# The last pair's eight combined pieces: from GpSimd's queue to VectorE's, in a two-block transformer kernel

## Chip, cores and metric

The kernel runs on one core of a Trainium2 chip. The metric is the device time of one execution in microseconds (us); the median of several runs is compared. All arithmetic is in float32.

## What is computed

Two blocks run one after the other on a sequence of 2048 tokens of width 1024. Only the second block is touched. Cut to what matters, it is:

```python
proj = rms_norm(h, norm_w) @ w_in
u_f, g_f, q, k, v, g_a = split(proj)
f = fft2(u_f, axes=(1, 3)).real ; f = einsum(f, w_fourier)
y_f = f * silu(g_f)
for c in three dilated configurations:
    o_c, lse_c = dilated_window_attention(q, k, v, ...)
alpha = softmax(stack(lses), axis=0)
o = sum(alpha * stack(outs), axis=0)
y_a = o * silu(g_a)
h = h + concat([y_f, y_a]) @ w_out
```

The change concerns the two lines with `alpha` and `o`, and the product with `silu(g_a)`, for the last of four head pairs.

## The kernel before

**Stages.** The first block is followed by `dilated_attention` (four head pairs with three configurations each), `fourier` (the stage of the change) and `project_second` (the last projection). TensorE (PE) has most of the work in all of them. Every engine has its own queue, written out by hand, and works it off in order; semaphores join the queues. SyncE (SP) starts all the DMA transfers of this stage, each in its place in its queue.

**The combine.** When a pair's attention is done, its 128x2048 output is combined from three configurations in 8 pieces of 256 columns (`PIECES`, `NQ`). For each piece SP fetches 256 KB of the other two outputs and 128 KB of gate rows (`fetch_rows`, L2526, L2527) and two transfers of 192 KB of weights `alpha` (`fetch_alpha`, L2535). GpSimd's `combine` (L2586 to L2593) does five instructions: one product of 128x512, one product of 128x256, two additions of 128x256 and one product of 128x256 with the gate, which increments `mixed`. SP stores the piece when `mixed` says so (`keep_piece`, L2545). The last pair has four buffers for the pieces, which lie in tiles (`trig`, `co`) that the Fourier stage needs later. So `fetch_rows` for piece m (m of 4 or more) waits until piece m - 4 is combined, and `fetch_trig` waits for all of them. For pairs 0 to 2 this takes place in the attention stage, for the last pair inside `fourier`.

**The Fourier stage.** It has ND = 2 rounds d. A round has four steps f = 4d + v, v = 0 to 3, and each step forms one 2x2 block product out of seven products (Strassen-Winograd). One product is 8 PE instructions of 128x512. PE takes them in this order:

```python
ORDER = (1, 2, 4, 6, 5, 7, 3)
```

I write product (f, i) for product i of step f. Two steps share one set of weights: `load(n, i)` (L3471) fetches four quarters `raw` of 256 KB each, and GpSimd's `make(n, i)` (L3554) forms four combinations of them. Product (2, 1) reads quarter 0 as it comes. Product (2, 2) needs `make(N0 + 1, 1)` and `make(N0 + 1, 2)`, thus quarters 0, 1 and 3. Between products (2, 1) and (2, 2) stands `weigh_channels` (L3633, 8 small matmuls). ScalarE copies products 1 and 4 out (`hold`), VectorE adds the other five (`add`, L3819) and GpSimd does two additions for each step (`join(f, 1)` L3565, `join(f, 2)` L3568). In the even steps VectorE also forms new input sums (`change`, L3791 to L3796), and ahead of steps 2 and 3 it folds the sequence (`fold`, L3832 to L3840, 12 instructions), which waits for `join(1, 2)`. After the steps come the transform's matmuls (`coefficients`, `transform`).

**Who waits for whom.** A product may start when the bank it writes was emptied four products earlier. Product (f, 7) thus waits for `add(f, 2)`, and product (f, 3) for the copy of product 4. SP's queue in this stage before the change, behind the first four pieces and the constants: piece 4, keep 0, piece 5, keep 1, quarter 0, piece 6, keep 2, piece 7, keep 3, quarter 3, keep 4, quarter 2, keeps 5 to 7, the transform's tables, the quarters of the next two steps. GpSimd's queue: `join(0, 2)`, pieces 0 to 2, `join(1, 1)`, piece 3, make 1, `join(1, 2)`, piece 4, makes 2 and 3, piece 5, make 4, pieces 6 and 7, and on with step 2.

Of the kernel before, what the change touches and what calls it, by code (L numbers as in the profile page):

```python
# [8 lines left out]
ALU = mybir.AluOpType  # L9
# [21 lines left out]
PAIRS = HALF // P  # L31
# [2428 lines left out]
class Combine:  # L2460
# [119 lines left out]
    def combine(self, nc, pool, g, m, dst=None):  # L2580
# [11 lines left out]
        pool.wait_ge(self.summed, 2 * n + 2)  # L2592
        nc.gpsimd.tensor_tensor(own if dst is None else dst, own, gate, ALU.mult).then_inc(self.mixed, 1)  # L2593


def dilated_attention(nc, t, seven, late):

# [780 lines left out]
def fourier(nc, t, hT, mix, room, seven, late, tail):  # L3378
# [10 lines left out]
    N0 = 5 * PAIRS  # L3389
    ND = PAIRS // 2  # L3390
    LAST = PAIRS - 1
    with ExitStack() as ctx:
# [68 lines left out]
        with nc.Block() as block:  # L3461
            @block.sync
            def _(sp):
                def load(n, i):
                    last = 2 * (n - N0) - 1
                    sp.wait_ge(made, 4 * (n - 1) + {0: 1, 1: 3, 3: 3, 2: 4}[i])
                    if i != 1:
                        sp.wait_ge(prod, product_no(last, {0: 1, 2: 3, 3: 6}[i]))
                    c0 = seven.columns(n)[i % 2]
                    k0 = h * (i // 2)  # L3470
                    sp.dma_start(raw[:, i], w_v[:, k0:k0 + h, c0:c0 + P]).then_inc(raw_in[i], 16)  # L3471

                def fetch_trig(k):
                    sp.wait_ge(late.mixed, late.PIECES * PAIRS)
                    sp.dma_start(trig[:, k], t["trig"][k]).then_inc(trig_in, 16)

                def fetch_wd(d):
                    need(sp, ab_done, d)
                    for g in range(2 * d, 2 * d + 2):
                        for i in range(2):  # L3480
                            sp.dma_start(wd[i * half:(i + 1) * half, g % 2, i * half:(i + 1) * half], t["w_fourier_2"][2 * g + i]).then_inc(wd_in, 16)

                def fetch_out(k):
                    pair = tail.ROW.index(k) if k < PAIRS else k
                    sp.dma_start(wo[:, k], t["w_out_2"][pair * P:(pair + 1) * P, :]).then_inc(late.wo_in[k], 16)

                def fetch_att(m):
                    sp.dma_start(room[:, m], t["att_rows"][m]).then_inc(late.att_in, 16)

                late.fetch_stats(sp, t, LAST)  # L3490
                for m in range(4):
                    late.fetch_rows(sp, t, LAST, m)
                load(N0 + 1, 1)
                late.store_alpha(sp, t, LAST)
                for m in range(4):
                    late.fetch_alpha(sp, t, LAST, m)
                sp.wait_ge(once, 2)
                fetch_wd(0)
                sp.dma_start(chan[:], t["chan_trig"]).then_inc(consts, 16)
                sp.dma_start(alt_row[:], t["alternate"][:, 0:P]).then_inc(consts, 16)  # L3500
                sp.dma_start(alt_col[:], t["alternate"][0, 0:P].unsqueeze(1)).then_inc(consts, 16)
                for m in range(2):
                    late.fetch_piece(sp, t, LAST, m + 4)
                    late.keep_piece(sp, t, LAST, m)
                load(N0 + 1, 0)
                late.fetch_piece(sp, t, LAST, 6)
                late.keep_piece(sp, t, LAST, 2)
                late.fetch_piece(sp, t, LAST, 7)
                late.keep_piece(sp, t, LAST, 3)
                load(N0 + 1, 3)  # L3510
                late.keep_piece(sp, t, LAST, 4)
                load(N0 + 1, 2)
                for m in range(5, late.PIECES):
                    late.keep_piece(sp, t, LAST, m)
                for k in range(NK):
                    fetch_trig(k)
                for i in (0, 1, 3, 2):
                    load(N0 + 2, i)
                fetch_wd(1)
                for i in (0, 1, 3, 2):  # L3520
                    load(N0 + 3, i)
                sp.wait_ge(prod, product_no(4 * ND - 1, 5))
                for k in range(PAIRS, KC):
                    fetch_out(k)
                for k in range(PAIRS):
                    fetch_out(k)
                sp.wait_ge(late.kept, 16 * late.PIECES * PAIRS)
                for m in range(3):
                    fetch_att(m)
                sp.wait_ge(coef, 2 * (LAST - 1) + 2)  # L3530
                sp.wait_ge(mids, ND)
                fetch_att(3)

            @block.gpsimd
            def _(pool):
                def make(n, i):

                    last = 2 * (n - N0) - 1
                    if i == 1:
                        pool.wait_ge(raw_in[0], 16 * (n + 1))  # L3540
                        pool.wait_ge(raw_in[1], 16 * (n + 1))
                        dst, lhs, rhs = mixed_w[:, 0], raw[:, 1], raw[:, 0]
                    elif i == 2:
                        pool.wait_ge(raw_in[3], 16 * (n + 1))
                        pool.wait_ge(made, 4 * n + 1)
                        dst, lhs, rhs = mixed_w[:, 1], raw[:, 3], mixed_w[:, 0]
                    elif i == 3:
                        dst, lhs, rhs = mixed_w[:, 2], raw[:, 3], raw[:, 1]
                    else:
                        pool.wait_ge(raw_in[2], 16 * (n + 1))  # L3550
                        pool.wait_ge(made, 4 * n + 2)
                        dst, lhs, rhs = mixed_w[:, 3], raw[:, 2], mixed_w[:, 1]
                    pool.wait_ge(prod, product_no(last, {1: 4, 2: 2, 3: 5, 4: 7}[i]))
                    nc.gpsimd.tensor_tensor(dst, lhs, rhs, ALU.subtract).then_inc(made, 1)  # L3554

                def join(f, what):
                    d = f // 4
                    if what == 1:
                        pool.wait_ge(full, 5 * f + 1)
                        pool.wait_ge(held, 2 * f + 2)  # L3560
                        if f % 4 < 2:
                            need(pool, mixed, 2 * d)
                        elif d > 0:
                            pool.wait_ge(late.kept, 16 * late.PIECES * PAIRS)
                        nc.gpsimd.tensor_tensor(target(f, 1, 0), u2[:], y, ALU.add).then_inc(pooled, 1)  # L3565
                    else:
                        pool.wait_ge(full, 5 * f + 3)
                        nc.gpsimd.tensor_tensor(target(f, 1, 1), u2[:], y, ALU.add).then_inc(pooled, 1)  # L3568

                nc.gpsimd.memset(wd[:], 0.0).then_inc(once, 1)  # L3570
                nc.gpsimd.memset(one[:], 1.0).then_inc(once, 1)
                late.factors_pool(nc, pool, LAST)
                join(0, 1)
                late.weights_pool(nc, pool, LAST)
                join(0, 2)
                for m in range(3):
                    late.combine(nc, pool, LAST, m)
                join(1, 1)
                late.combine(nc, pool, LAST, 3)
                make(N0 + 1, 1)  # L3580
                join(1, 2)
                late.combine(nc, pool, LAST, 4)
                make(N0 + 1, 2)
                make(N0 + 1, 3)
                late.combine(nc, pool, LAST, 5)
                make(N0 + 1, 4)
                for m in range(6, late.PIECES):
                    late.combine(nc, pool, LAST, m)
                for f in range(2, 4 * ND):
                    join(f, 1)  # L3590
                    more = f % 2 == 1 and f + 1 < 4 * ND
                    if more:
                        make(N0 + f // 2 + 1, 1)
                    join(f, 2)
                    if more:
                        for i in (2, 3, 4):
                            make(N0 + f // 2 + 1, i)
# [183 lines left out]
            def _(dve):  # L3781
# [68 lines left out]
                for d in range(ND):  # L3850
# [3 lines left out]
                    for v in range(4):  # L3854
# [3 lines left out]
                        if v % 2 == 0:  # L3858
                            change(f + v, 2)
                            if f + v == 0:  # L3860
                                late.invert_dve(nc, dve, LAST)
                            change(f + v, 4)
                        add(f + v, 6)
                        if v % 2 == 0:
                            change(f + v, 6)
                        for i in (5, 7, 3):
                            add(f + v, i)
                    if d == ND - 1:
                        tail.make(nc, dve, late)
                    finish(2 * d)  # L3870
# [110 lines left out]
```

## Time and profile before

| what | value |
| --- | --- |
| three runs | 3421.71, 3421.85 and 3423.47 us, median 3421.85 us |
| profiled execution | 3427.26 us, its span 3425.4 us, mean granted clock of TensorE 0.99 |
| busy PE, VectorE (DVE), ScalarE (ACT), GpSimd (POOL) | 97%, 38%, 30%, 27% of the span |
| step products of the Fourier stage's first round | from 2977.63 us on |
| the same of its second round | from 3104.29 us on |
| first matmul of the last projection | 3227.59 us |

All stretches are counted from the start of the span. The profiled execution lasted 5.4 us longer than the median of the runs. A busy share is the time in which instructions of an engine ran; PEld is the loading of weights, which overlaps PE.

### The profile page before, as it was taken

How to read it: one execution, taken by the hardware profiler on the slowest of the kernel's cores; microseconds unless marked ns; L12 is line 12 of the kernel's file. 1: busy time of each engine (PE TensorE's matmuls, PEld its weight loads, DVE VectorE, ACT ScalarE, POOL GpSimd, SP SyncE). 2: the span in 40 equal slices, each digit the busy share in tenths (PEclk: the TensorE clock that was granted, in tenths of full speed). 3: DMA queues.
4: the chain of work that ended last, by engine and by line, in shares of the span. 5: the costliest groups of instructions: out<-in, count | busy, mean ns of one | idle time of the engine just before them, and what ended most of it. 6: DMA issues, size and time to landing. Idle time of an engine off the chain costs nothing. (4 is left out here: it accounts for less than half of the span.)

```text
span 3425.4 us, 43810 instructions
## 1 busy us (share of the span) xinstructions
PE 3307.9 (97%) x16379; PEld 1812.2 (53%) x16379; DVE 1299.9 (38%) x2804; ACT 1016.2 (30%) x2409; POOL 923.5 (27%) x705
## 2 busy tenths in 40 slices
PE   8999999998999999898999999999999999999999
PEld 4485858584455455444454545454545454545544
DVE  3334343445244244444233323332333243544522
ACT  4314141412324134223233423342334143411100
POOL 1002020205442532632311152115211521161232
PEclk9999999999999999999999999999999999999999
DMA  6101010113121112432162546344634464340321
GB/s 226 34 24 38 21 38 13 33 50 82 30 47 21 49 34 79 131 98 69 34 33 32 44 110 39 30 49 107 37 29 49 107 38 28 59 116 13 139 95 61
DMA packets 282365, 202.43 MB, mean 59 GB/s; under 512 B 124380, under 2 KB 249708, under 8 KB 278528
## 3 DMA queue, kind: packets, MB, share of 16 engines
q1 hardware_dynamic: 279052, 199.62, 31.2%
q8 instruction: 132, 2.16, 0.3%
q14 instruction: 77, 0.63, 0.1%
q10 hardware_dynamic: 3104, 0.01, 0.1%
HBM read 153.79 MB, written 45.81 MB: 58 GB/s over the span
## 5 line engine op out<-in xcount | busy, mean ns | idle before, releaser
L2412 PE MATMUL d<-hT,w_tiles 128*128 128x512 f32 x1280 | 578.3, 595 | 5.3 <-DMA w_tiles<-in_w_in 5.3
L2412 PE MATMUL d<-w_room,w_tiles 128*128 128x512 f32 x960 | 434.0, 595 | 2.6 <-POOL w_tiles L2357 2.6
L2412 PEld LDWEIGHTS d<-hT,w_tiles 128*128 128x128 f32 x1280 | 242.0, 190 | 303.4 <-issue 296.2
L549 PE MATMUL m<-hT,w 128*128 128x512 f32 x704 | 321.1, 593 | 1.3 <-ACT pre L699 1.3
L2412 PEld LDWEIGHTS d<-w_room,w_tiles 128*128 128x128 f32 x960 | 180.5, 190 | 223.5 <-issue 218.6
L2449 POOL TENSOR_TENSOR w_z<-w_u,w_y 128x512 f32<-128x512 f32 x40 | 50.7, 1267 | 800.4 <-ACT w_y L2418 787.2
L1364 PE MATMUL n<-hT,wo 128*128 128x512 f32 x512 | 226.6, 597 | 4.7 <-DMA wo<-in_w_in 4.7
L549 PEld LDWEIGHTS m<-hT,w 128*128 128x128 f32 x704 | 124.9, 191 | 116.0 <-issue 115.8
L1364 PE MATMUL n<-mix_na,wo 128*128 128x512 f32 x384 | 169.4, 594 | 1.0 <-POOL wo L1264 1.0
L497 POOL TENSOR_TENSOR hn<-hn 128x512 f32<-128x512 f32 x16 | 17.5, 1094 | 544.3 <-DVE hn L866 544.3
L1364 PEld LDWEIGHTS n<-hT,wo 128*128 128x128 f32 x512 | 96.8, 191 | 125.5 <-issue 120.0
L3074 ACT ACTIVATE mix_f<-sneg,negmax 128x192 f32<-128x192 f32 (+1 forms) x384 | 160.7, 423 | 8.1 <-DVE negmax L3188 8.1
L563 PEld LDWEIGHTS m<-w,hT 128*128 128x128 f32 x1280 | 143.6, 192 | 2.4 <-issue 1.4
L563 PE MATMUL m<-w,hT 128*128 128x128 f32 x1280 | 143.9, 275 | 0.8 <-DVE v L815 0.8
L1364 PEld LDWEIGHTS n<-mix_na,wo 128*128 128x128 f32 x384 | 71.7, 190 | 87.7 <-issue 85.0
L3188 DVE CUSTOM_DVE_ANT_0 sneg<-d,bias 128x192 f32<-128x192 f32 (+1 forms) x384 | 108.2, 323 | 24.3 <-PE d L2919 15.5
L3622 PE MATMUL f<-hT,w_tiles 128*128 128x512 f32 x256 | 111.6, 592 | 1.2 <-PEq L76 1.2
L2441 DVE TENSOR_TENSOR w_u<-d,w_u 128x512 f32<-128x512 f32 x64 | 44.3, 692 | 166.8 <-PE d L2412 110.9
L2885 PE MATMUL d<-sq,ones 128*128 128x512 f32 x192 | 98.8, 596 | 4.1 <-ACT sq L3040 4.1
L3045 ACT ACTIVATE rt<-d,eps 128x512 f32<-128x512 f32 x96 | 66.0, 687 | 108.3 <-PE d L2885 108.3
L2919 PE MATMUL d<-kT,mix_f 64*64 64x192 f32 (+1 forms) x1536 | 80.2, 319 | 17.7 <-issue 12.8
L2933 PE MATMUL d<-ident,mix_f 128*128 128x128 f32 x600 | 85.8, 280 | 9.0 <-ACT mix_f L3074 7.5
(399 smaller groups left out, 5213.8 us busy)
## 6 DMA issues: line engine op xcount, KB each, us to landing
w_tiles<-in_w_in SPq DMA_DIRECT2D x96, 256.0 KB, 3.0
mix_f<-alpha SPq DMA_DIRECT2D x48, 192.0 KB, 6.4
ada<-in_w_ada SPq DMA_DIRECT2D x8, 1024.0 KB, 11.6
xg<-in_x SPq DMA_DIRECT2D x4, 2048.0 KB, 16.2
w<-in_w_in SPq DMA_DIRECT2D x16, 512.0 KB, 3.9
rb<-r_rows SPq DMA_DIRECT2D x16, 512.0 KB, 4.9
wo<-in_w_in SPq DMA_DIRECT2D x32, 256.0 KB, 3.4
mix_ml<-in_x SPq DMA_DIRECT2D x16, 512.0 KB, 3.4
```

The source lines that it names most:

```text
L549: last = nc.tensor.matmul(bank[n % 2][:], w[:, k], hT[:, k, (n % 4) * TB:(n % 4 + 1) * TB], start=(k == 0), stop=(k == KC - 1))
L563: last = nc.tensor.matmul(bank[n % 2][:, j * P:(j + 1) * P], hT[:, k, c * P:(c + 1) * P], w[:, k], start=(k == 0), stop=(k == KC - 1))
L1364: last = nc.tensor.matmul(bank_of(f, i)[:], w[:, k], xs[k], start=(k == 0), stop=(k == h - 1))
L2412: last = nc.tensor.matmul(bank[self.bank_of(n, j, i)][:], w[:, k], x[k], start=(k == 0), stop=(k == h - 1))
L2449: nc.gpsimd.tensor_tensor(self.z[:], u, self.y[:], ALU.add).then_inc(self.pooled, 1)
L2885: nc.tensor.matmul(bank[S_BANK][:], ones[:], sq[:, e % 2], start=True, stop=True).then_inc(ssq, 1)
L2919: last = nc.tensor.matmul(bank[b][dst, c0:c0 + n], q[src, u * half:(u + 1) * half], kT[src, k0:k0 + n], start=True, stop=True)
L2933: last = nc.tensor.transpose(bank[T_BANK + j][:, i * P:(i + 1) * P], prob[:, u % (2 * BU), part_ * P:(part_ + 1) * P], ident[:])
L3045: nc.scalar.activation(rt[:, e % 2], bank[S_BANK][:], ACT.Ln, bias=epst[:, 0:1], scale=1.0 / half).then_inc(rooted, 1)
L3074: nc.scalar.activation(prob[:, u % (2 * BU), off:off + n], sneg[:, (U * a + u) % 6, 0:n], ACT.Exp, bias=negmax[:, c, u:u + 1], scale=-1.0, ...
L3188: nc.vector.tensor_tensor_reduce(out=sneg[:, (U * a + u) % 6, 0:n], in0=bank[b][:, c0:c0 + n], in1=bias[:, i % 2, c, t0:t0 + n], scale=1.0 ...
L3622: last = nc.tensor.matmul(bank_of(f, i)[:], w[:, k], xs[k], start=(k == 0), stop=(k == h - 1))
```

## The change

A method `combine_dve` is added, which issues the same five instructions on VectorE with the same semaphores. The eight calls of `combine` for the last pair leave GpSimd's queue. On VectorE piece 0 comes behind `add(1, 2)`, pieces 1 to 3 behind `add(1, 5)`, `add(1, 7)` and `add(1, 3)`, pieces 4 to 6 behind the same three additions of step 2, and piece 7 directly behind piece 6. GpSimd has `join(1, 1)`, make 1, `join(1, 2)`, makes 2 to 4. In SP's queue quarter 3 comes directly behind quarter 0, and quarter 2 behind keep 2, before piece 7; the keeps 3 to 7 follow. Quarter 0 keeps its place behind piece 5 and keep 1.

```diff
+    def combine_dve(self, nc, dve, g, m):
+
+        n = self.PIECES * g + m
+        landed, alpha, others, gate = self.piece(g, m)
+        own = self.o[:, m * self.NQ:(m + 1) * self.NQ]
+        dve.wait_ge(landed, 64 * (m // 4 + 1 if g == PAIRS - 1 else n // 2 + 1))
+        nc.vector.tensor_tensor(others, others, alpha[:, 1:3], ALU.mult).then_inc(self.weighed, 1)
+        nc.vector.tensor_tensor(own, own, alpha[:, 0], ALU.mult).then_inc(self.weighed, 1)
+        dve.wait_ge(self.weighed, 2 * n + 2)
+        nc.vector.tensor_tensor(own, own, others[:, 0], ALU.add).then_inc(self.summed, 1)
+        dve.wait_ge(self.summed, 2 * n + 1)
+        nc.vector.tensor_tensor(own, own, others[:, 1], ALU.add).then_inc(self.summed, 1)
+        dve.wait_ge(self.summed, 2 * n + 2)
+        nc.vector.tensor_tensor(own, own, gate, ALU.mult).then_inc(self.mixed, 1)
@@ SP's queue in fourier
                 load(N0 + 1, 0)
+                load(N0 + 1, 3)
                 late.fetch_piece(sp, t, LAST, 6)
                 late.keep_piece(sp, t, LAST, 2)
+                load(N0 + 1, 2)
                 late.fetch_piece(sp, t, LAST, 7)
-                late.keep_piece(sp, t, LAST, 3)
-                load(N0 + 1, 3)
-                late.keep_piece(sp, t, LAST, 4)
-                load(N0 + 1, 2)
-                for m in range(5, late.PIECES):
+                for m in range(3, late.PIECES):
                     late.keep_piece(sp, t, LAST, m)
@@ GpSimd's queue in fourier
                 join(0, 2)
-                for m in range(3):
-                    late.combine(nc, pool, LAST, m)
                 join(1, 1)
-                late.combine(nc, pool, LAST, 3)
                 make(N0 + 1, 1)
                 join(1, 2)
-                late.combine(nc, pool, LAST, 4)
-                make(N0 + 1, 2)
-                make(N0 + 1, 3)
-                late.combine(nc, pool, LAST, 5)
-                make(N0 + 1, 4)
-                for m in range(6, late.PIECES):
-                    late.combine(nc, pool, LAST, m)
+                for i in (2, 3, 4):
+                    make(N0 + 1, i)
@@ VectorE's queue in fourier
+                        if f + v == 1:
+                            late.combine_dve(nc, dve, LAST, 0)
                         add(f + v, 6)
                         if v % 2 == 0:
                             change(f + v, 6)
-                        for i in (5, 7, 3):
+                        for m, i in enumerate((5, 7, 3)):
                             add(f + v, i)
+                            if 0 < f + v < 3:
+                                late.combine_dve(nc, dve, LAST, 3 * (f + v) - 2 + m)
+                        if f + v == 2:
+                            late.combine_dve(nc, dve, LAST, 7)
```

## Rows read from the trace of the kernel before

**Rows 1.** The page's busy times: engine, busy us, share of the span, instructions.
```profile
PE 3307.9 (97%) x16379; PEld 1812.2 (53%) x16379; DVE 1299.9 (38%) x2804; ACT 1016.2 (30%) x2409; POOL 923.5 (27%) x705
```

**Rows 2.** Timeline, PE, first round: start us, duration us, engine, line, count, [idle before].
```profile
3029.21 1.05 PE L3633 MATMUL f<-wd,chan 128*128 128x128 f32 x8
3032.84 12.26 PE L3622 MATMUL f<-w_room,w_tiles 128*128 128x512 f32 x24 [2.58 <-POOL w_tiles L3554]
3044.94 13.90 PE L3622 MATMUL f<-hT,w_tiles 128*128 128x512 f32 x32
...
3104.29 3.60 PE L3622 MATMUL f<-hT,w_tiles 128*128 128x512 f32 x8
```

**Rows 3.** Timeline, PE, the same place of the second round.
```profile
3155.79 1.05 PE L3633 MATMUL f<-wd,chan 128*128 128x128 f32 x8
...
3166.98 13.90 PE L3622 MATMUL f<-hT,w_tiles 128*128 128x512 f32 x32
```

**Rows 4.** Busy time by stretch: stretch, length, PE, PEld, DVE, ACT, POOL, clock, DMA.
```profile
3034.00:3035.00 1.00, 1.00 (x2) 0.34 (x1) 1.00 (x3) 0.00 (x0) 1.00 (x2) 0.50 0.05 16
```

**Rows 5.** Timeline, PE, two restarts at the attention stage's beginning.
```profile
1616.57 5.51 PE L2412 MATMUL d<-hT,w_tiles 128*128 128x512 f32 x8 [5.25 <-DMA w_tiles<-in_w_in]
1624.65 3.70 PE L2412 MATMUL d<-w_room,w_tiles 128*128 128x512 f32 x8 [2.58 <-POOL w_tiles L2357]
```

**Rows 6.** Timeline, SP's queue: issue of piece 5's rows and of quarters 0, 3, 2.
```profile
3010.35 0.38 SPq L2526 DMA_DIRECT2D trig<-o_rows  x1
...
3013.49 0.59 SPq L3471 DMA_DIRECT2D w_tiles<-in_w_in  x1
...
3024.84 0.51 SPq L3471 DMA_DIRECT2D w_tiles<-in_w_in  x1
...
3031.49 0.38 SPq L3471 DMA_DIRECT2D w_tiles<-in_w_in  x1
```

**Rows 7.** DMA issues at 3013.49, 3024.84, 3031.49 and 2713.51: size, us to landing.
```profile
w_tiles<-in_w_in SPq DMA_DIRECT2D x1, 256.0 KB, 8.8
w_tiles<-in_w_in SPq DMA_DIRECT2D x1, 256.0 KB, 6.6
w_tiles<-in_w_in SPq DMA_DIRECT2D x1, 256.0 KB, 3.3
w_tiles<-in_w_in SPq DMA_DIRECT2D x1, 256.0 KB, 7.1
```

**Rows 8.** Timeline, SP, attention stage: a quarter issued behind a piece and a keep.
```profile
2713.51 0.43 SPq L2345 DMA_DIRECT2D w_tiles<-in_w_in  x1
```

**Rows 9.** Timeline, VectorE: steps 1 and 2, fold of step 3, a join.
```profile
3008.81 0.69 DVE L3819 TENSOR_TENSOR u<-f,x 128x512 f32<-128x512 f32 x1 [6.18 <-PE f L3622]
...
3019.11 0.69 DVE L3819 TENSOR_TENSOR u<-f,u 128x512 f32<-128x512 f32 x1 [2.45 <-PE f L3622]
...
3025.98 0.69 DVE L3819 TENSOR_TENSOR w_room<-f,x 128x512 f32<-128x512 f32 x1 [2.74 <-PE f L3622]
...
3038.28 0.69 DVE L3819 TENSOR_TENSOR u<-f,x 128x512 f32<-128x512 f32 x1
...
3059.15 1.22 DVE L3832 TENSOR_TENSOR w_room<-w_room 128x1024 f32<-128x1024 f32 x1
...
3062.54 0.42 DVE L3839 TENSOR_TENSOR w_room<-w_room 128x256 f32<-128x256 f32 x1
...
3064.36 0.68 DVE L3819 TENSOR_TENSOR u<-f,x 128x512 f32<-128x512 f32 x1
...
3100.15 0.68 DVE L3362 TENSOR_TENSOR w_room<-w_room 128x511 f32<-128x511 f32 x1
```

**Rows 10.** Timeline, GpSimd: pieces 0 and 1 begin; makes 2 and 3.
```profile
3001.63 1.27 POOL L2586 TENSOR_TENSOR trig<-trig 128x512 f32<-128x512 f32 x1 [4.46 <-DMA trig<-alpha]
...
3005.95 1.27 POOL L2586 TENSOR_TENSOR trig<-trig 128x512 f32<-128x512 f32 x1
...
3031.52 2.67 POOL L3554 TENSOR_TENSOR w_tiles<-w_tiles 128x512 f32<-128x512 f32 x2 [0.48 <-DMA w_tiles<-in_w_in]
```

## The prediction, made before the changed kernel ran

> **What bounds the kernel now.** I read the page's busy times first: TensorE is busy for 97% of the span, VectorE for 38% and GpSimd for 27% [rows 1]. Work that moves from GpSimd to VectorE therefore pays only where TensorE waits for one of them. So the second view is TensorE's timeline of the Fourier stage, whose two rounds do the same matmuls; the round without combined pieces is the measure for the other. From the small matmuls between products (2, 1) and (2, 2) to the fourth product of that step the first round takes 3044.94 - 3029.21 = 15.73 us [rows 2], the second 3166.98 - 3155.79 = 11.19 us [rows 3]. The difference, 4.54 us, is all that this stage can give back at this place: elsewhere the rounds agree within 0.1 us (3029.21 - 2977.63 = 51.58 us against 3155.79 - 3104.29 = 51.50 us; the first start stands in the table above).
>
> Of the 4.54 us, 2.58 us are a wait for make 2 on GpSimd [rows 2]. Make 2 began at 3031.52, 0.48 us after piece 4, when quarter 3 had landed [rows 10]: quarter and engine came almost together. Behind the wait TensorE ran at the lower of its clocks, 1.2 instead of 2.4 GHz (granted 0.50 at 3034 [rows 4]); the 24 matmuls took 12.26 us, where 32 take 13.90 at full clock, thus 24 take 10.46 with the tail [rows 2]. That is 1.8 us. The last 0.16 us are the rest of the gap.
>
> **The change, part by part.** *Pieces on VectorE.* A piece is one instruction of 128x512 and four of 128x256, all with both inputs in SBUF. The nearest rows are 0.68 us (128x511) and 0.42 us (128x256) [rows 9]. So a piece costs 0.68 + 4 x 0.42 = 2.4 us, and eight cost 19 us. On GpSimd a piece took 3005.95 - 3001.63 = 4.3 us [rows 10]; 35 us leave it. Bounds for a piece on VectorE: 2.0 us by the longer row's rate (0.68 us for 511 columns is 0.34 us for 256, so 0.68 + 4 x 0.34), 4.3 us if it is no faster than GpSimd. I take 2.4, since the rows are of the same engine and shape.
>
> *When the pieces are done.* add(1, 2) starts at 3008.81, add(1, 5) at 3019.11, add(1, 3) at 3025.98 [rows 9], add(1, 7) midway at 3022.5. Their times come from TensorE and stay. Piece 0 ends at 3008.8 + 0.6 + 2.4 = 3011.8. Piece 1 ends at 3019.1 + 0.6 + 2.4 = 3022.1, piece 2 at 3025.6 and piece 3 at 3029.0. Before, GpSimd had finished piece 1 at 3010.3. This is the point of the whole sum: SP may fetch piece 5 only when piece 1 is combined, and quarter 0 stands in SP's queue behind piece 5 and keep 1.
>
> *SP's queue.* Before, piece 5's first transfer was issued at 3010.35 and quarter 0 at 3013.49, 3.14 us later [rows 6]. Now piece 5 goes at 3022.2 and quarter 0 at 3025.3, quarter 3 right behind at 3025.9. Product (2, 1) wants quarter 0 at 3029.21 - 3.43 = 3025.8 (3.43 us for a product: 13.90 us for four, less the tail). The quarter has been issued for only half a microsecond by then. All that SP issues between is counted: piece 4's fetch waits until 3011.8 without anyone caring, since piece 4 is needed 40 us later; piece 6 goes at 3026.5, quarter 2 at about 3029.5, piece 7 behind it.
>
> *How long quarter 0 takes.* No row shows it from this place, so I bound it. Behind two pieces it took 8.8 us, behind pieces 6 and 7 quarter 3 took 6.6, with little before it quarter 2 took 3.3; in the attention stage, behind exactly one piece and one keep, 7.1 us [rows 7, 8]. The last is the nearest pattern; here piece 6 follows closely, so I take 7.2. Quarter 0 lands at 3032.5. Ends: 3028.6 (3.3) and 3034.1 (8.8).
>
> The Trainium skill's page "DMA: Bandwidth & Descriptors" (section "Anatomy of one DMA") fits one transfer as about 2.0 us plus bytes over 436 GB/s. For 256 KB that would be an estimate of 2.6 us, and the sum would come out at no loss or a small gain. The four landings above, 3.3 to 8.8 us, speak against using it for a queue with other transfers in it.
>
> *The new wait.* TensorE stands before product (2, 1) for 3032.5 - 3025.8 = 6.7 us. Afterwards the low clock has to be paid. After a wait of 5.25 us the first 8 matmuls took 5.51 us; after one of 2.58 us they took 3.70 [rows 5]: 1.8 us more. Together 8.5 us.
>
> *The old wait.* Make 1 runs from 3032.5 to 3033.8, join(1, 2) to 3035.0, make 2 (quarter 3 landed about 3034) to 3036.3; 1.3 us each is half of the 2.67 us of two makes [rows 10]. TensorE reaches product (2, 2) at 3032.5 + 3.4 + 1.8 + 0.9 = 3038.6. So this wait is gone: the 4.54 us come back, with 2 us to spare.
>
> *Sum.* 8.5 - 4.5 = +4.0 us.
>
> *What lies beside other work.* join(1, 2) is 11 us later than before, and fold waits for it: it runs from 3035.0 to between 3040.2 (5.2 us, as from 3059.15 to 3064.36) and 3046.6 (11.6 us, as before from 3026.7 to 3038.28 beside GpSimd's pieces) [rows 9]. Then add(2, 2) frees the bank for product (2, 7), which starts at 3038.6 + 4 x 3.43 = 3052.3. Cover 5.7 us at the least. In step 2 add(2, 6) waited for a join behind GpSimd's pieces; now it doesn't. Pieces 6 and 7 stand ahead of fold for step 3: add(2, 3) at 3059.4, pieces until 3064.9, fold until 3070.1, add(3, 2) until 3070.8; product (3, 7) needs it at 3076.4. Cover 5.6 us. If either cover is gone, TensorE waits by the excess. The transform's tables (fetched when piece 7 is done, now 3065 instead of 3053.4) are needed after 3087; no cost. Quarter 2 and make 4 are needed at product (2, 7); no cost. ScalarE's queue is untouched.
>
> The sum stands against the profiled execution, 3427.26 us, thus 3431.3 us for such an execution. That one was 5.4 us above the median of the runs; against the median, 3421.85 + 4.0 = **3425.9 us**.
>
> **The rivals.** *A, quarter 0 comes through quickly.* Before its piece SP issues nothing for 7 us, so the DMA queue is empty, and the quarter might take 3.3 us as at 3031.49 [rows 7]. Wait 2.8 us, with the low clock 1.8 more: 4.6 - 4.5 = +0.1, so 3421.9 us. After a wait of 2.58 us the clock did stay high once [rows 5]; then 2.8 - 4.5 = -1.7, so 3420.1 us. Against it: piece 5 with 768 KB and keep 1 stand directly ahead.
>
> *B, VectorE becomes the bound (slower by over 0.2%).* Both-inputs-in-SBUF instructions of VectorE and GpSimd's lengthen each other: fold took 11.6 instead of 5.2 us beside GpSimd's pieces [rows 9]. If a piece costs 4.3 us on VectorE and fold 11.6, add(3, 2) comes 2 x 1.9 + 6.4 = 10.2 us later than above. The point from which it decides is the cover of 5.6 us at product (3, 7); price 4.6 us, in all +8.6 us, 3430.5 us. Against it: GpSimd has almost nothing to do in this stretch any more.
>
> The Trainium skill's page "Perfetto Trace Analysis" (section "Optimizing Scalar/DVE Operations") says that, as the two share a read port of SBUF, moving work between them might not help. Applied without reserve it would give B.
>
> *C, quarter 0 takes over 10 us,* because pieces 5 and 6 and quarter 3 share the engines with it: from 9.6 us of wait on (landing after 3035.4) the whole is slower by over 0.2%, 3429 us and more. The longest landing of a quarter here, 8.8 us, speaks against it (that gives 8.3 + 1.8 - 4.5 = +5.6, 3427.5 us).
>
> *D, the change doesn't do what it says:* the pieces can't fail to move, but the old wait could stay if quarter 3 lands after about 3037. It would add its excess to the new one, 1 or 2 us.
>
> **How the numbers follow.** Forecast with D 0.75 (3423 to 3428.5), A 0.15 (3420 to 3423), B 0.06, C 0.04. A measurement of this kernel can tell about 0.2%, here 6.8 us, from no change. Faster by that isn't to be had from a place that has 4.5 us to give: 0.02, for things that I don't see. Slower by that are B and C: 0.10. Within: 0.88. The range, 3420.5 to 3429.5, takes in the landing from 3.3 to 8.8 us and most of D, and leaves out B, the worst of C and the best of A.
>
> **What would show it.** In TensorE's timeline, a wait of 6 to 7 us before product (2, 1), released by the DMA of quarter 0, and none before product (2, 2). In SP's queue, quarter 0 issued at about 3025.3, after piece 5 at 3022.2. Eight pieces of 2.4 us on VectorE, and no wait of TensorE at (2, 7) or (3, 7). From the small matmuls to the fourth product 11.2 us as in the second round. Wrong it is if quarter 0 lands before 3029 (A), if a piece takes over 3 us or TensorE waits for add(3, 2) (B), or if the first round's step products don't get longer.

## The result, and the profile of the changed kernel

The changed kernel takes 3428.17 us (median of 20 runs, 3422.87 to 3434.80), the kernel before 3421.78 us (median of 20, 3417.93 to 3429.66). The ratio is 1.0018, with a 95% interval of 1.0012 to 1.0024: some 6 us slower, inside the forecast range and above its middle. The profiled execution took 3428.94 us, its span 3427.1 us.

The page's busy times of the changed kernel answer to [rows 1]:

```profile
PE 3307.2 (97%) x16379; PEld 1810.3 (53%) x16379; DVE 1313.9 (38%) x2844; ACT 1016.0 (30%) x2409; POOL 884.6 (26%) x665
```

40 instructions went from GpSimd (POOL) to VectorE (DVE). GpSimd is busy for 39 us less, VectorE for only 14 us more, TensorE as long as before. The sum of busy time fell, and the time rose. So one has to look at the waits. TensorE's timeline of the first round (start us, duration us, engine, line, count, idle before), answering to [rows 2]:

```profile
2971.91 5.37 PE L3627 MATMUL f<-hT,w_tiles 128*128 128x512 f32 x8 [1.23 <-PEq L76]
...
3011.45 10.46 PE L3627 MATMUL f<-hT,w_tiles 128*128 128x512 f32 x24
3029.10 6.07 PE L3627 MATMUL f<-hT,w_tiles 128*128 128x512 f32 x8 [7.19 <-DMA w_tiles<-in_w_in]
3035.01 1.05 PE L3638 MATMUL f<-wd,chan 128*128 128x128 f32 x8
3035.90 10.46 PE L3627 MATMUL f<-w_room,w_tiles 128*128 128x512 f32 x24
3046.20 13.90 PE L3627 MATMUL f<-hT,w_tiles 128*128 128x512 f32 x32
...
3105.55 3.60 PE L3627 MATMUL f<-hT,w_tiles 128*128 128x512 f32 x8
```

The third row is product (2, 1). It waited 7.19 us for quarter 0, and its 8 matmuls took 6.07 us instead of 3.60. The old wait is gone: from the small matmuls to the fourth product it is 3046.20 - 3035.01 = 11.19 us, exactly as in the second round [rows 3]. From its first product to the second round's first, the first round takes 133.64 us; it was 3104.29 - 2977.63 = 126.66 us before. Of the 7.0 us more, 1.7 are in the very first product (5.37 us), which is not the change's doing (see the last run below).

SP's queue in the same stretch, which answers to [rows 6]; x2 in the sixth row are quarters 0 and 3:

```profile
3010.06 0.60 SPq L2545 DMA_DIRECT2D att_rows<-mix_f  x1
3018.11 0.38 SPq L2526 DMA_DIRECT2D trig<-o_rows  x1
3018.53 0.47 SPq L2527 DMA_DIRECT2D trig<-g_rows  x1
3019.04 1.24 SPq L2535 DMA_DIRECT2D trig<-alpha  x2
3020.33 0.60 SPq L2545 DMA_DIRECT2D att_rows<-mix_f  x1
3021.03 1.00 SPq L3486 DMA_DIRECT2D w_tiles<-in_w_in  x2
3022.09 1.04 SPq L2526 DMA_DIRECT2D co<-o_rows  x1
```

SP did nothing from 3010.7 to 3018.1, where it stood before piece 5 and waited for piece 1. Then it issued piece 5 and keep 1, and quarter 0 at 3021.03, while TensorE wanted it at 3021.75. The DMA view gives the time from that issue to its landing, which answers to [rows 7]:

```profile
w_tiles<-in_w_in SPq DMA_DIRECT2D x1, 256.0 KB, 8.0
```

Piece 1 on VectorE, in its timeline:

```profile
3015.69 0.68 DVE L2601 TENSOR_TENSOR trig<-trig 128x512 f32<-128x512 f32 x1
3016.29 0.42 DVE L2602 TENSOR_TENSOR mix_f<-mix_f,trig 128x256 f32<-128x256 f32 x1
3016.74 0.42 DVE L2604 TENSOR_TENSOR mix_f<-mix_f,trig 128x256 f32<-128x256 f32 x1
3017.20 0.42 DVE L2606 TENSOR_TENSOR mix_f<-mix_f,trig 128x256 f32<-128x256 f32 x1
3017.66 0.42 DVE L2608 TENSOR_TENSOR mix_f<-mix_f,trig 128x256 f32<-128x256 f32 x1
```

It lasts 2.4 us, as against 4.3 on GpSimd [rows 10]. The engine is faster, but the piece starts only behind add(1, 5). Counted from the round's first product, and without the 1.7 us of that product, it ends 44.5 us into the round; on GpSimd it ended some 12 us sooner.

### The profile page after: what moved, and what is told of

It is laid out like the page before. It is cut to its first block and busy times, and to the rows that moved or that the text cites. A ratio compares the mean times of both kernels' runs of the same rounds, so it can differ in the third digit from the quotient of the medians.

```text
span 3427.1 us, 43810 instructions
## 1 busy us (share of the span) xinstructions
PE 3307.2 (97%) x16379; PEld 1810.3 (53%) x16379; DVE 1313.9 (38%) x2844; ACT 1016.0 (30%) x2409; POOL 884.6 (26%) x665
```

## Experiments

Each run is compared with runs of the kernel before on the same chip. With the ratio I give the length of the first round, from its first product to the second round's first, since a profile shows it to a tenth of a microsecond, while single runs differ by some us. It is 122.1 us where TensorE waits for nothing in it. Where an interval takes in 1, the time alone shows no difference from the kernel before; there the argument rests on the waits and on the length of the round.

| run | wait of TensorE in the round | first round, us | ratio and interval |
| --- | --- | --- | --- |
| before | 2.58 at (2, 2) | 126.66 | 1 |
| changed | 7.19 at (2, 1) | 133.64 | 1.0018 (1.0012 to 1.0024) |
| changed, again | 7.36 at (2, 1) | 131.65 | 1.0016 (1.0007 to 1.0025) |
| quarters early | none | 122.11 | 0.9983 (0.9974 to 0.9992) |
| quarters early, again | none | 122.11 | 0.9981 (0.9972 to 0.9990) |
| quarters behind the wait, ahead of piece 5 | none | 122.11 | 0.9991 (0.9982 to 1.0000) |
| quarter 0 alone | 4.25 at (2, 2) | 128.32 | 1.0005 (0.9996 to 1.0014) |
| SP's order alone, on the kernel before | 3.40 at (2, 2) | 128.84 | 0.9995 (0.9986 to 1.0004) |
| GpSimd, makes 2 and 3 first | 2.20 at (2, 7), 1.82 at (3, 1) | 128.36 | 1.0011 (1.0001 to 1.0020) |
| GpSimd, join (2, 1) ahead too | 2.12 at (2, 7) | 126.44 | 1.0000 (0.9991 to 1.0009) |
| GpSimd, make 4 ahead too | none | 122.11 | 0.9986 (0.9978 to 0.9995) |
| four more instructions per piece | 2.55, 2.15 and 9.05 | 140.14 | 1.0043 (1.0029 to 1.0057) |

### Quarters early

The edit, cut to the lines that move:

```diff
+                load(N0 + 1, 0)
+                late.fetch_piece(sp, t, LAST, 4)
+                late.keep_piece(sp, t, LAST, 0)
+                load(N0 + 1, 3)
+                late.fetch_piece(sp, t, LAST, 5)
+                late.keep_piece(sp, t, LAST, 1)
-                for m in range(2):
-                    late.fetch_piece(sp, t, LAST, m + 4)
-                    late.keep_piece(sp, t, LAST, m)
-                load(N0 + 1, 0)
-                load(N0 + 1, 3)
```

> The changed kernel, with quarter 0 issued ahead of piece 4, quarter 3 ahead of piece 5 and quarter 2 behind keep 2; VectorE's and GpSimd's queues as changed. Theory (the place of the quarters behind pieces that wait for VectorE is the whole cost): no wait of TensorE at product (2, 1) or (2, 2), the first round of the Fourier stage 122 us long from its first product to the second round's first (126.7 before, 133.6 after the change), time about 4.5 us below the kernel before, some 3417.5 us. Rival (VectorE's 19 us of pieces or their contention with GpSimd cost TensorE as well): a wait at product (2, 7) or (3, 7), and the time stays at or above the kernel before. Second rival (the moved DMA traffic itself): quarter 0 lands late again.

Measured: 3417.57 us against 3423.95 us, ratio 0.9983, thus 5.8 us less (2.7 to 8.9 by the interval), where 4.5 was expected. TensorE's timeline of the stretch in which the changed kernel waited:

```profile
3011.23 13.90 PE L3631 MATMUL f<-hT,w_tiles 128*128 128x512 f32 x32
3024.96 1.05 PE L3642 MATMUL f<-wd,chan 128*128 128x128 f32 x8
3025.85 10.46 PE L3631 MATMUL f<-w_room,w_tiles 128*128 128x512 f32 x24
```

No gap is left. VectorE's pieces, their 19 us and their contention with GpSimd cost TensorE nothing; the first rival falls. Quarter 0 landed 3.4 us after its issue, 15 us ahead of its use, so the second falls too. The change with this order is the fastest version found, together with the one on GpSimd below.

### Quarters behind the wait, ahead of piece 5

The wait for piece 1 stays ahead of the quarters, so they can't come before 3015.4 in this profile. Only the 900 KB (768 KB of piece 5, 128 KB of keep 1) change sides.

```diff
                 late.fetch_piece(sp, t, LAST, 4)
                 late.keep_piece(sp, t, LAST, 0)
+                sp.wait_ge(late.mixed, late.PIECES * LAST + 2)
+                load(N0 + 1, 0)
+                load(N0 + 1, 3)
                 late.fetch_piece(sp, t, LAST, 5)
                 late.keep_piece(sp, t, LAST, 1)
-                load(N0 + 1, 0)
-                load(N0 + 1, 3)
```

> The changed kernel, with quarters 0 and 3 issued directly ahead of piece 5 instead of behind piece 5 and keep 1; SP's wait for piece 1 stays ahead of them. It separates the two halves of the delay: the late issue and the slow landing behind 900 KB. Theory (both count): quarter 0 is issued at once when piece 1 is done, 3 us sooner than in the changed kernel, and lands in 3 to 4 us instead of 8, so that TensorE waits at product (2, 1) for under 1 us, and at (2, 2) not at all; time 3 to 4.5 us below the kernel before. Rival (the landing of 8 us belongs to the transfers behind it in the queue, or to the place in memory): it takes 7 us or more again and TensorE waits for 4 us; time as before or above.

Measured: 3420.36 us against 3423.95 us, ratio 0.9991. SP's queue, and the landing of quarter 0 in the DMA view:

```profile
3015.41 0.95 SPq L3486 DMA_DIRECT2D w_tiles<-in_w_in  x2
```
```profile
w_tiles<-in_w_in SPq DMA_DIRECT2D x1, 256.0 KB, 3.0
```

3.0 us instead of 8.0, from the same place in memory, with quarter 3 and then a piece behind it as in the changed kernel. So the slow landing belongs to what was queued ahead. Of the 8 us by which quarter 0 comes sooner to hand, 3 are the earlier issue and 5 the quicker landing. The Trainium skill's page "DMA: Bandwidth & Descriptors" (section "Queues, rings and completion order") says that descriptors of one ring are consumed in their order; these two landings agree with it. The same page's fit (section "Anatomy of one DMA — SWDGE (gpsimd) path") is stated for one transfer issued from GpSimd. Applied to SP's 256 KB all the same, it is an estimate of 2.6 us; the landing came near that ahead of the piece (3.0 us) and not behind it (8.0 us).

### Quarter 0 alone

```diff
                 late.fetch_piece(sp, t, LAST, 4)
                 late.keep_piece(sp, t, LAST, 0)
+                load(N0 + 1, 0)
                 late.fetch_piece(sp, t, LAST, 5)
                 late.keep_piece(sp, t, LAST, 1)
-                load(N0 + 1, 0)
                 load(N0 + 1, 3)
```

> The changed kernel, with quarter 0 alone moved ahead of piece 5 (behind keep 0); quarter 3 stays behind keep 1. Theory (each quarter has its own due time, and quarter 3 behind piece 5 is too late for product (2, 2) as well, which the longer wait had hidden): no wait at product (2, 1), but one of 2.5 to 4 us at product (2, 2), released by make 2 or quarter 3, and low clock behind it; time within 1.5 us of the kernel before. Rival (quarter 0 was the only late one): no wait, time 4.5 us below the kernel before.

Measured: 3425.38 us against 3423.95 us, ratio 1.0005. TensorE's timeline, and GpSimd's with makes 2 and 3:

```profile
3023.38 1.05 PE L3642 MATMUL f<-wd,chan 128*128 128x128 f32 x8
3028.68 12.26 PE L3631 MATMUL f<-w_room,w_tiles 128*128 128x512 f32 x24 [4.25 <-POOL w_tiles L3571]
```
```profile
3027.09 2.94 POOL L3571 TENSOR_TENSOR w_tiles<-w_tiles 128x512 f32<-128x512 f32 x2 [7.56 <-DMA w_tiles<-in_w_in]
```

The wait moved from product (2, 1) to (2, 2), a little longer than I had put it. In the changed kernel quarter 3 is as late as quarter 0, and only the wait for quarter 0 hid that. So the old wait is not cured by moving the pieces. It is gone from the changed kernel because TensorE comes to product (2, 2) late, and only for as long as it does.

### SP's order alone

The kernel before, pieces on GpSimd, with the change's order in SP's queue.

```diff
                 load(N0 + 1, 0)
+                load(N0 + 1, 3)
                 late.fetch_piece(sp, t, LAST, 6)
                 late.keep_piece(sp, t, LAST, 2)
-                late.fetch_piece(sp, t, LAST, 7)
-                late.keep_piece(sp, t, LAST, 3)
-                load(N0 + 1, 3)
-                late.keep_piece(sp, t, LAST, 4)
                 load(N0 + 1, 2)
-                for m in range(5, late.PIECES):
+                late.fetch_piece(sp, t, LAST, 7)
+                for m in range(3, late.PIECES):
                     late.keep_piece(sp, t, LAST, m)
```

> The kernel before with the change's order in SP's queue alone (quarter 3 directly behind quarter 0, quarter 2 behind keep 2, before piece 7); the pieces stay on GpSimd. Theory (SP's new order is harmless where pieces are done early; the loss comes from VectorE finishing piece 1 later): quarter 0 issued at about the same time as before, no wait at product (2, 1); the wait at (2, 2) gets shorter by at most 0.5 us, since make 2 then follows piece 4 at once; time within 1 us of the kernel before. Rival (the new order of SP's queue is what costs): a wait at product (2, 1) of several us, time above the kernel before.

Measured: 3421.16 us against 3423.95 us, ratio 0.9995. No wait at (2, 1), as expected; so SP's new order isn't what costs. But the wait at (2, 2) got longer, 3.40 instead of 2.58 us, and the round by 2.2 us. GpSimd's timeline, piece 4:

```profile
3020.11 1.27 POOL L2586 TENSOR_TENSOR trig<-trig 128x512 f32<-128x512 f32 x1
3021.34 1.71 POOL L2587 TENSOR_TENSOR mix_f<-mix_f,trig 128x256 f32<-128x256 f32 x1
3023.13 1.58 POOL L2589 TENSOR_TENSOR mix_f<-mix_f,trig 128x256 f32<-128x256 f32 x1
...
3026.40 2.84 POOL L3552 TENSOR_TENSOR w_tiles<-w_tiles 128x512 f32<-128x512 f32 x2
```

Quarter 3 is there in time now, and makes 2 and 3 begin directly behind piece 4, without the 0.48 us for the quarter. Piece 4 itself, though, takes 6.3 us: it runs beside VectorE's fold. It took as long in the kernel before (6.2 us from its start at 3024.79), which I had missed. So the old wait is made of quarter 0, which starts make 1, and of piece 4; quarter 3 had at most the 0.48 us in it. That the wait grew comes from make 1. These are its rows in the kernel before and in this run, and the issue of quarters 0 and 3 in this run:

```profile
3022.34 1.27 POOL L3554 TENSOR_TENSOR w_tiles<-w_tiles 128x512 f32<-128x512 f32 x1 [2.15 <-DMA w_tiles<-in_w_in]
```
```profile
3017.66 1.27 POOL L3552 TENSOR_TENSOR w_tiles<-w_tiles 128x512 f32<-128x512 f32 x1 [3.16 <-DMA w_tiles<-in_w_in]
```
```profile
3008.61 1.72 SPq L3471 DMA_DIRECT2D w_tiles<-in_w_in  x2
```

Make 1 began 3017.66 - 2971.86 = 45.8 us into the round, before 3022.34 - 2977.63 = 44.7. Of these 1.1 us, 0.9 are the issue of quarter 0 (36.75 us into the round instead of 35.86, since SP needed longer to issue piece 5's transfers) and 0.2 its landing (9.0 us after the issue instead of 8.8). The wait is 0.8 us longer for it, and the low clock behind it cost 3.2 us instead of 1.8; nothing shows that either belongs to the new order. By the round the ratio should be 1.0006, just above the measured interval; that difference I can't explain. The Trainium skill's page "SBUF — State Buffer" (section "SBUF: two separate sides") says that VectorE and GpSimd exclude each other at one port for the whole instruction, where VectorE's has two inputs in SBUF and GpSimd's reads SBUF; instructions of 0.73 us alone that take 1.71 and 1.58 us here agree with it.

### The pieces left on GpSimd, in three orders

If only the order in the queues matters, the gain must be had without VectorE. All three runs have SP's queue in the order quarter 0, piece 4, keep 0, piece 5, keep 1, piece 6, keep 2, quarter 3, piece 7, keep 3, quarter 2, keeps 4 to 7. First, makes 2 and 3 go ahead of piece 4:

```diff
                 join(1, 2)
-                late.combine(nc, pool, LAST, 4)
                 make(N0 + 1, 2)
                 make(N0 + 1, 3)
+                late.combine(nc, pool, LAST, 4)
                 late.combine(nc, pool, LAST, 5)
                 make(N0 + 1, 4)
```

> The kernel before with its pieces left on GpSimd, makes 2 and 3 moved ahead of piece 4 in GpSimd's queue, and quarter 0 ahead of piece 4, quarter 3 behind keep 2, quarter 2 behind keep 3 in SP's queue. It asks whether the old wait could be had without VectorE. Theory (GpSimd is too full in this stretch: its pieces 5 to 7 then end at about 3053, and join(2, 1) behind them is needed for the bank of product (3, 1) at 3050.7): the wait at (2, 2) is gone, one of 1 to 4 us appears before product (3, 1), released by add(2, 6); time from as before to 3 us below. Rival (GpSimd has room enough): no wait in the first round, 4.5 us below the kernel before.

Measured: 3424.63 us against 3422.46 us, ratio 1.0011. TensorE's timeline:

```profile
3042.74 8.83 PE L3624 MATMUL f<-hT,w_tiles 128*128 128x512 f32 x16 [2.20 <-POOL w_tiles L3556]
3053.39 3.70 PE L3624 MATMUL f<-hT,w_tiles 128*128 128x512 f32 x8 [1.82 <-DVE mix_f L3821]
```

The second wait is the expected one, before product (3, 1) for add(2, 6) behind join(2, 1). The first, for make 4 behind piece 5 at product (2, 7), I had not seen. With it the time is above the kernel before and not up to 3 us below, as I had expected. In the second run join(2, 1) goes ahead of piece 6:

```diff
                 make(N0 + 1, 4)
+                join(2, 1)
                 for m in range(6, late.PIECES):
                     late.combine(nc, pool, LAST, m)
                 for f in range(2, 4 * ND):
-                    join(f, 1)
+                    if f > 2:
+                        join(f, 1)
```

> The run with makes 2 and 3 ahead of piece 4 on GpSimd, and join(2, 1) ahead of pieces 6 and 7 as well; VectorE takes no piece. Theory (only the order in the queues matters, not which engine combines): no wait at (2, 2) nor at (3, 1); time about 4.5 us below the kernel before, equal to the changed kernel with early quarters (ratio 0.9983). Rival (VectorE's pieces are needed for the gain): a wait of some us stays in step 2 or 3, and the time is above that of the early quarters by 2 us or more.

Measured: 3421.49 us against 3422.46 us, ratio 1.0000. The wait at (3, 1) is gone, the one at (2, 7) is left. By this run alone the rival stood: the round is 4.3 us longer than with the early quarters. In the third run make 4 goes ahead of piece 5:

```diff
                 late.combine(nc, pool, LAST, 4)
-                late.combine(nc, pool, LAST, 5)
                 make(N0 + 1, 4)
+                late.combine(nc, pool, LAST, 5)
                 join(2, 1)
```

> The run with the join ahead of pieces 6 and 7, and make 4 ahead of piece 5 as well; all pieces on GpSimd. The run before it had one wait left in the first round, 2.1 us for make 4 at product (2, 7), with 1.8 us of low clock behind it. Theory (only the order of the queues matters, not the engine that combines): that wait is gone and none takes its place; the first round takes 122 us and the time is about 4.5 us below the kernel before, as with VectorE's pieces and early quarters. Rival (GpSimd has no room): a wait of 2 us or more at (2, 7), (3, 1) or (3, 7).

Measured: 3419.76 us against 3425.80 us, ratio 0.9986. TensorE's timeline:

```profile
3010.69 13.90 PE L3626 MATMUL f<-hT,w_tiles 128*128 128x512 f32 x32
3024.42 1.05 PE L3637 MATMUL f<-wd,chan 128*128 128x128 f32 x8
3025.31 10.46 PE L3626 MATMUL f<-w_room,w_tiles 128*128 128x512 f32 x24
3035.62 13.90 PE L3626 MATMUL f<-hT,w_tiles 128*128 128x512 f32 x32
```

No wait, 122.11 us, on the same chip as the early quarters (0.9981), and the intervals overlap by most of their width. So no effect of the engine that combines can be seen in the time; what each queue has ahead of a make, a join or a quarter is what decides here.

### Four more instructions per piece

The early quarters again, and in each piece on VectorE four more instructions of 128x512 (the larger of a value and itself). The edit, cut to the piece:

```diff
+        for i in range(4):
+            if m + i > 0:
+                dve.wait_ge(self.extra, 4 * m + i)
+            nc.vector.tensor_tensor(others, others, others, ALU.max).then_inc(self.extra, 1)
+        dve.wait_ge(self.extra, 4 * m + 4)
         nc.vector.tensor_tensor(others, others, alpha[:, 1:3], ALU.mult).then_inc(self.weighed, 1)
```

> The changed kernel with early quarters, and in each of VectorE's eight pieces four more instructions of 128x512 (the larger of a value and itself, which changes nothing), each with a wait for the one before it: some 2.9 us more for each piece, 23 us in all. It measures the cover that the forecast gave as 5.6 us at product (3, 7), and the rival in which VectorE becomes the bound. Theory (cover about 8 us there once TensorE no longer waits at (2, 1) is wrong; it is product (3, 7)'s start less the end of add(3, 2)): VectorE ends add(3, 2) about 8 us too late, TensorE waits that long before product (3, 7), low clock behind it adds 2, and the time is about 10 us above that of the early quarters, 5 us above the kernel before. Rival (the cover is wide): no wait, time as with early quarters alone, 5 to 6 us below the kernel before.

Measured: 3435.25 us against 3422.46 us, ratio 1.0043. TensorE's timeline of the round:

```profile
3039.96 12.22 PE L3637 MATMUL f<-hT,w_tiles 128*128 128x512 f32 x24 [2.55 <-DVE u L3834]
...
3061.42 3.67 PE L3637 MATMUL f<-w_room,w_tiles 128*128 128x512 f32 x8 [2.15 <-DVE mix_f L3834]
...
3077.57 8.77 PE L3637 MATMUL f<-hT,w_tiles 128*128 128x512 f32 x16 [9.05 <-DVE u L3834]
```

The wait before product (3, 7) is the expected one (9.05 us, some 8 expected), released by add(3, 2). Two others came first, before (2, 7) and (3, 6), which I had put at nothing. So the round is 18.0 us longer than with the early quarters alone, where I had expected 10, and the time 14.7 us above the kernel before by the ratio (9.9 to 19.5 by the interval), where I had expected 5. That the wait at (3, 7) came out near 8 us is in part luck: two errors offset each other, as VectorE's timeline of the early quarters shows:

```profile
3059.67 0.68 DVE L3828 TENSOR_TENSOR u<-f,x 128x512 f32<-128x512 f32 x1
```

This is add(3, 2), which ends at 3060.35; product (3, 7) starts at 3060.19 + 3.43 = 3063.62 there. The cover is 3.3 us and not the 5.8 of the changed kernel, since TensorE, without a wait, comes sooner. With the longer pieces add(3, 2) ended 106.5 us into the round instead of 87.0, and TensorE was already some 7 us late by the first two waits.

So VectorE as the bound is a real mechanism; it decides when the pieces cost a little over twice what they do (5.2 us for one that runs by itself). In the changed kernel it doesn't come to that.

### The early quarters and the changed kernel once more

No new edit; both on one chip, beside the third order on GpSimd.

> The changed kernel with early quarters once more, on the same chip as the changed kernel itself and as the version with everything on GpSimd. Expected: ratio to the kernel before 0.998 to 0.999 again, no wait of TensorE in the first round of the Fourier stage but at its start, quarter 0 landing in 3 to 4 us.

> The changed kernel itself again, as the measure on this chip. Theory (its loss is one wait of about 7 us at product (2, 1) with 2 to 2.5 us of low clock, less the 4.5 us of the old wait): wait of 6.5 to 8 us again, time 4 to 7 us above the kernel before and 9 to 11 us above the one with early quarters. If the lower clock at the very first product of the round, 1.7 us in its first profile, belongs to the change, it appears again here; if it is chance, it needn't.

Measured: early quarters 3419.59 us (0.9981), changed kernel 3431.71 us (1.0016), kernel before 3425.80 us. The first round of the early quarters is again 122.11 us, and quarter 0 landed in 3.2 us. TensorE's timeline of the changed kernel:

```profile
2977.38 3.67 PE L3627 MATMUL f<-hT,w_tiles 128*128 128x512 f32 x8 [1.23 <-PEq L76]
...
3033.04 5.61 PE L3627 MATMUL f<-hT,w_tiles 128*128 128x512 f32 x8 [7.36 <-DMA w_tiles<-in_w_in]
```

The first product takes 3.67 us as in the kernel before, so the 5.37 us of the changed kernel's first profile are not the change's doing. The round is 131.65 us long, 5.0 us more than before, and that is what the profile accounts for: 7.4 us of wait and 2.0 of low clock, less 4.5 of the old wait. By the medians the changed kernel is 5.9 us above the kernel before, as expected, and 12.1 us above the early quarters, a little more than the expected 9 to 11.

## Why the prediction was right

The changed kernel came out as forecast in mechanism and in size: 3428.2 us against 3425.9, in the range of 3420.5 to 3429.5 but in its upper part. The forecast was one wait of 6.7 us at product (2, 1), released by quarter 0, with 1.8 us of low clock, less the 4.54 us of the old place: +4.0 us. Point by point:

- *Pieces.* 2.4 us each, forecast and measured. Beside a join of GpSimd one instruction of one piece took 1.49 instead of 0.42 us; nobody waited for it.
- *Piece 1.* Forecast 3.0 us after add(1, 5) starts; measured from 3015.08 to 3018.08, the same.
- *Issue of quarter 0.* Forecast 3.1 us behind the end of piece 1, measured 2.9.
- *Landing.* Forecast 7.2 us, measured 8.0 us and in the second profile 8.2 (issued at 3024.80, used at 3033.04). This is the mis-sized term of the sum, 0.9 us too small. I took the attention stage's 7.1 us with a tenth for what follows; the 8.8 us of this very stage [rows 7] was the other row at hand, and it would have been too long by nearly as much. The run with quarter 0 alone has two more from such a place, each behind one piece and one keep: 7.6 us for quarter 0 and 7.8 for quarter 3.
- *Wait and low clock.* Forecast 6.7 and 1.8 us; measured 7.19 and 2.5, then 7.36 and 2.0. The low clock was 0.2 to 0.7 us dearer.
- *The old wait.* Forecast gone, with 2 us to spare; measured gone. Makes 2 and 3 ran from 3031.57 to 3035.04 together, and TensorE came to product (2, 2) at 3035.90. The run with quarter 0 alone showed what I hadn't said: without the new wait the old one comes back, and longer (4.25 us instead of 2.58). And I had called piece 4 and quarter 3 nearly equal causes of it; the run with SP's order alone shows that it stays, and grows, with quarter 3 in time.
- *Cover at product (2, 7).* Forecast 5.7 us at the least; add(2, 2) ended at 3040.61 and the product started at 3046.20 + 3.43 = 3049.63, thus 9.0 us. The fold before it took 8.2 us, between the 5.2 and 11.6 of the forecast.
- *Cover at product (3, 7).* Forecast 5.6 us. add(3, 2) ended at 3067.17 + 0.68 = 3067.85, and the product started at 3070.23 + 3.43 = 3073.66: 5.8 us.

The sum with the measured terms, means of the two profiles, is 7.3 + 2.2 - 4.5 = +5.0 us. The rounds bear it out: the first, without the 1.7 us of its first product, is 5.3 us longer than before, the second 5.0. The runs say 1.0012 to 1.0024, that is 4.1 to 8.2 us. The 1 us between 5.0 and the middle, 6.2, isn't settled; 5.0 lies inside the interval.

The rivals: quarter 0 quickly through (A) is refuted for this order, 8.0 us, and shown for the order with the quarters ahead of piece 5, 3.0 us. VectorE as the bound (B) is refuted for the change and shown at twice the cost of a piece. A landing over 10 us (C) never occurred; the longest of a quarter of the Fourier stage, in all twelve profiles, is 9.0 us. The old wait staying beside the new one (D) did not occur.

## What to carry to other kernels

Where work moves between engines, don't ask first what it costs there but when it ends there, and then read down every queue in which someone waits for its end: here a transfer that had nothing to do with the pieces stood behind one of them in SP's queue. Put transfers that feed the bounding engine ahead of every entry that waits for something, as far as their own conditions allow; here a few moved lines were worth some 10 us against the changed kernel and turned a loss into a gain. A wait that goes because another one gives it cover is not cured, and an engine that looks too full may only have its queue in the wrong order. A cover belongs to one schedule: the one at product (3, 7) shrank from 5.8 to 3.3 us when the wait ahead of it was taken away.

## What the runs showed of the hardware

The price of the low clock behind a wait did not grow with the wait. These are TensorE's excess times over full clock in the matmuls behind a wait, each from the timeline of its run (24 matmuls take 10.46 us at full clock, 8 take 3.60, and 16, by the difference of 3.43 us for each 8, 7.03): 1.8 us after waits of 2.12, 2.20, 2.55, 2.58 and 4.25 us; 2.5 and 2.0 us after 7.19 and 7.36 us; 1.7 us after 9.05 us; 0.1 us after 1.82 and 2.15 us, and in [rows 5] after one of 2.58 us. After 3.40 us it was 3.2 us (the run with SP's order alone, 24 matmuls in 13.63 us). In the changed kernel's first profile the clock was low behind a wait of only 1.23 us, and behind the same wait in the eleven other profiles it wasn't. The granted clock in the changed kernel's second profile, in stretches of 1 us:

```profile
3029.00:3030.00 1.00, 0.00 (x0) 0.00 (x0) 0.00 (x0) 0.00 (x0) 0.00 (x0) 1.00 0.98 238
3030.00:3031.00 1.00, 0.00 (x0) 0.00 (x0) 0.00 (x0) 0.00 (x0) 0.00 (x0) 0.55 0.92 282
...
3036.00:3037.00 1.00, 1.00 (x2) 0.44 (x2) 1.00 (x1) 0.00 (x0) 1.00 (x2) 0.53 1.00 286
3037.00:3038.00 1.00, 1.00 (x3) 0.38 (x2) 1.00 (x2) 0.00 (x0) 1.00 (x1) 1.00 1.02 289
```

The column before the last two is the granted clock, as a share of 2.4 GHz: it fell to half, 1.2 GHz, some 4 us into the wait, and rose at about 3037, 4 us after the matmuls had begun again. In the first profile it fell some 5 us into the wait and rose 5 us after the restart, and there the excess was 2.5 instead of 2.0 us. In these runs a wait of over 2 us thus mostly cost its own length and some 2 us more; what decides between 0.1 and 1.8 us after waits of nearly the same length stays open.
